# Eight-core encoder layer: sum of squares two units behind its projection, five unit banks, branch A's loads amid the projections

### Which function is being tuned?

```python
h = rms_norm(x, g_mix)
proj = h @ w_in                                  # (N, S, 8960)
qa, ka, va, qb, kb, vb, qm, gate_logits = jnp.split(proj, split_at, axis=-1)
qa, ka = rms_norm(qa, gq_a), rms_norm(ka, gk_a)  # over each head's 64 channels
oa = banded_attention(qa, ka, va, ...)           # |i-j| <= 128, ALiBi, sink
qb, kb = rms_norm(qb, gq_b), rms_norm(kb, gk_b)  # over 128 channels
ob = dilated_attention(qb, kb, vb, ...)          # dilations 1, 4, 16
mh = rms_norm(mem, g_mem); mk, mv = jnp.split(mh @ w_mem_kv, 2, axis=-1)
om = memory_attention(rms_norm(qm, gq_m), rms_norm(mk, gk_m), mv)
gates = jax.nn.sigmoid(gate_logits + b_gate)
x = x + jnp.sum(gates * (branches @ w_branch), axis=2) @ w_out
x = x + jnp.square(jax.nn.relu(rms_norm(x, g_mlp) @ w_up)) @ w_down
```

### What was edited?

The sum of squares of unit u stands behind the projection of unit u + 2 (`PLAG`), with four buffers of squares for two, and rstd and the final product follow it at the same distance. Units use five banks (0, 1, 2, 3, 6); of the transposes, rows 0 to 3 alternate between banks 6 and 7 and all later rows use bank 7. TensorE does the first two v units of branch B behind the last two projections. The loads of A's keys, its two tables and the first two query blocks are issued by SyncE in the projections, at unit 125 (in the block qb0), and the zeroing of the query buffers moves from VectorE to GpSimd there. Several SBUF buffers change places so that the buffers of A are free at that time.

```diff
@@ -169,7 +167,7 @@
-        sqb = ring("sqb", 2, [128, TT], BF16, 90, 1)
+        sqb = [place("sqb%d" % i, [128, TT], BF16, (90, 91, 186, 187)[i]) for i in range(4)]
...
@@ -190,14 +188,14 @@
-        oM = ring("oM", 2, [128, 4, TT], BF16, 174, 4)
-        PT = ring("PT", 4, [128, 512], BF16, 185, 1)
-        E = ring("E", 2, [128, 512], BF16, 189, 1)
-        rA = ring("rA", 2, [128, QTA], F32, 191, 1)
-        oA = ring("oA", 2, [128, 4, QTA], BF16, 193, 2)
-        vst = ring("vst", 2, [128, 4, 512], BF16, 197, 4)
-        qtm = ring("qtm", 2, [128, 4, TT], BF16, 90, 4)
-        rM = ring("rM", 2, [128, TT], F32, 106, 2)
+        PT = ring("PT", 4, [128, 512], BF16, 174, 1)
+        E = ring("E", 2, [128, 512], BF16, 178, 1)
+        rA = ring("rA", 2, [128, QTA], F32, 180, 1)
+        oA = ring("oA", 2, [128, 4, QTA], BF16, 106, 2)
+        vst = ring("vst", 2, [128, 4, 512], BF16, 90, 4)
+        oM = ring("oM", 2, [128, 4, TT], BF16, 185, 4)
+        rM = ring("rM", 2, [128, TT], F32, 193, 2)
+        qtm = ring("qtm", 2, [128, 4, TT], BF16, 197, 4)
...
@@ -239,23 +237,24 @@
-        pair_of = {}
-        seen = {}
+        PLAG = 2
+        pair_of, quad_of = {}, {}
+        seen, seen4 = {}, {}
...
-            pair_of[ui] = seen.get(ui % 2)
-            seen[ui % 2] = ui
+            pair_of[ui], quad_of[ui] = seen.get(ui % 2), seen4.get(ui % 4)
+            seen[ui % 2] = seen4[ui % 4] = ui
...
-        for ui in range(NU + 1):
+        for ui in range(NU + PLAG):
...
-            if ui >= 1 and units[ui - 1].kind == "f":
+            if ui >= PLAG and units[ui - PLAG].kind == "f":
...
-                n_fin[ui - 1] = k
+                n_fin[ui - PLAG] = k
...
@@ -296,6 +295,9 @@
+        UB = (0, 1, 2, 3, 6)
+        AT_A = 125
+        N_QA = max(sst_n[ui] for ui in f_units if units[ui].out in ("KA", "QA")) + 1
...
@@ -308,7 +310,10 @@
-            return bank[ui % 4]
+            return bank[UB[ui % 5]]
+
+        def bank_x(j):
+            return bank_t[6 + j % 2 if j < 4 else 7]
...
@@ -318,7 +323,6 @@
-            bk = 6 + j % 2
...
@@ -326,23 +330,23 @@
-                te.wait_ge(s_hT, j - 1)
+                te.wait_ge(s_hT, j - 1 if j < 5 else j)
...
-                i = te.transpose(out=bank_t[bk][:, kc, :], in_=xn[j % 2][:, kc * 128:(kc + 1) * 128], identity=ident[:])
+                i = te.transpose(out=bank_x(j)[:, kc, :], in_=xn[j % 2][:, kc * 128:(kc + 1) * 128], identity=ident[:])
...
-            for ui in range(NU + 1):
+            for ui in range(NU + PLAG):
...
-                    if ui >= 4:
-                        te.wait_ge(s_fin, n_fin[ui - 4])
+                    if ui >= 5:
+                        te.wait_ge(s_fin, n_fin[ui - 5])
...
@@ -353,7 +357,9 @@
-                ur = ui - 1
+                else:
+                    pe_v(ui - NU)
+                ur = ui - PLAG
...
@@ -361,8 +367,8 @@
-                              rhs=sqb[ur % 2][:], start=True, stop=True).then_inc(s_ss, 1)
-                for what, j in hook_at.get(ur, ()):
+                              rhs=sqb[ur % 4][:], start=True, stop=True).then_inc(s_ss, 1)
+                for what, j in hook_at.get(ui - 1, ()):
...
@@ -387,13 +393,13 @@
-            for ui in range(NU + 1):
+            for ui in range(NU + PLAG):
...
-                    if pair_of[ui] is not None:
-                        ac.wait_ge(s_ss, n_ss[pair_of[ui]])
-                    ac.activation(out=sqb[0][:], in_=bank_u(ui)[:, :], func=AF.Square).then_inc(s_sqA, 1)
-                ur = ui - 1
+                    if quad_of[ui] is not None:
+                        ac.wait_ge(s_ss, n_ss[quad_of[ui]])
+                    ac.activation(out=sqb[ui % 4][:], in_=bank_u(ui)[:, :], func=AF.Square).then_inc(s_sqA, 1)
+                ur = ui - PLAG
...
@@ -415,7 +421,7 @@
-            ve.tensor_tensor(out=dst, in0=bank_t[6 + j % 2],
+            ve.tensor_tensor(out=dst, in0=bank_x(j),
...
@@ -435,18 +441,18 @@
-            for ui in range(NU + 1):
+            for ui in range(NU + PLAG):
...
-                        if pair_of[ui] is not None:
-                            ve.wait_ge(s_ss, n_ss[pair_of[ui]])
+                        if quad_of[ui] is not None:
+                            ve.wait_ge(s_ss, n_ss[quad_of[ui]])
...
-                        ve.tensor_tensor(out=sqb[1][:], in0=cpb[:], in1=cpb[:], op=ALU.mult).then_inc(s_sqD, 1)
+                        ve.tensor_tensor(out=sqb[ui % 4][:], in0=cpb[:], in1=cpb[:], op=ALU.mult).then_inc(s_sqD, 1)
...
@@ -488,6 +494,11 @@
+                if ui == AT_A:
+                    gp.wait_ge(s_proj, last_of["mv"] + 1)
+                    for i in range(2):
+                        gp.memset(qtz[i][0:64, :, 1, :], 0.0).then_inc(s_zero, 1)
+                        gp.memset(qtz[i][64:128, :, 0, :], 0.0).then_inc(s_zero, 1)
...
@@ -512,9 +523,11 @@
-            for ui in range(1, NU + 1):
-                ur = ui - 1
+            for ui in range(PLAG, NU + PLAG):
+                ur = ui - PLAG
...
+                if ui == AT_A:
+                    sp_load_a()
...
@@ -524,7 +537,7 @@
-                for what, t in hook_at.get(ur, ()):
+                for what, t in hook_at.get(ui - 1, ()):
...
@@ -533,7 +546,7 @@
-        fillA, rest = paced(96, NA + LAG + NM + LAG, NA + NM - 4)
+        fillA, rest = paced(96 - PLAG, NA + LAG + NM + LAG, NA + NM - 4)
...
@@ -568,6 +581,8 @@
+            else:
+                te.wait_ge(s_fin, n_fin[max(ui for ui in range(NU) if UB[ui % 5] == k)])
...
@@ -595,7 +610,7 @@
-            kf = 0
+            kf = PLAG
...
@@ -604,6 +619,8 @@
+                        te.wait_ge(s_fin, N_FIN - 1)
+                    if i == 1:
...
@@ -668,8 +685,6 @@
-            ac.wait_ge(s_stg[0], 16 * (N_STG // 2))
-            ac.wait_ge(s_stg[1], 16 * (N_STG // 2))
...
@@ -692,14 +707,11 @@
-            ve.wait_ge(s_proj, NU)
-            ve.wait_ge(s_xnP, 32)
-            ve.wait_ge(s_stg[0], 16 * (N_STG // 2))
-            ve.wait_ge(s_stg[1], 16 * (N_STG // 2))
-            for i in range(2):
-                ve.memset(qtz[i][0:64, :, 1, :], 0.0).then_inc(s_zero, 1)
-                ve.memset(qtz[i][64:128, :, 0, :], 0.0).then_inc(s_zero, 1)
-            kf = 0
+            for i in range(NSST):
+                ve.wait_ge(s_sst[i], 16 * len(range(i, N_SST, NSST)))
+            for kf in range(PLAG):
+                dve_v(kf)
+            kf = PLAG
...
@@ -740,11 +752,11 @@
-        def sp_a():
+        def sp_load_a():
...
-                sy.wait_ge(s_sst[i], 16 * len(range(i, N_SST, NSST)))
+                sy.wait_ge(s_sst[i], 16 * len(range(i, N_QA, NSST)))
...
-            sy.wait_ge(s_proj, NU)
+            sy.wait_ge(s_proj, last_of["mv"] + 1)
...
@@ -752,9 +764,14 @@
-            kf = 0
+            sp_load_qz(1)
+
+        def sp_a():
+            for kf in range(PLAG):
+                sp_v(kf)
+            kf = PLAG
...
-                if i % 12 == 0 and i // 12 + 1 < NQA:
+                if i % 12 == 0 and 2 <= i // 12 + 1 < NQA:
...
@@ -832,6 +849,8 @@
+            for i in range(2):
+                sy.wait_ge(s_stg[i], 16 * (N_STG // 2))
...
```

### Where does the old version spend its time?

The page is one execution under the profiler, slowest core; times in us unless marked ns, Lnnn a source line. Parts: engine busy times, 40 slices in busy tenths (PEclk is TensorE's granted clock), DMA queues, the critical chain, the costliest instruction groups (busy, mean ns, idle before and its releaser), DMA issues.

```text
span 2948.9 us, 44569 instructions; the slowest of 8 cores (2923.2 to 2948.9 us)
## 1 busy us (share of the span) xinstructions
PE 2564.5 (87%) x13515; PEld 1229.9 (42%) x13780; DVE 1384.7 (47%) x2213; ACT 1275.2 (43%) x2190; POOL 376.6 (13%) x303
## 2 busy tenths in 40 slices
PE   6889999995888879988894788876799999999998
PEld 3444333332444335544552344433244444444443
DVE  5666567774666335655564566642031231231221
ACT  5666666664777656576564122222020120120220
POOL 2111000000000001331233544430000000000000
PEclk9999999997999989999997899988899999999999
DMA  6446322224223367646774676649511011011010
GB/s 148 130 129 115 77 71 72 72 72 118 78 69 83 116 177 202 176 137 199 178 192 138 211 261 219 227 135 191 88 72 72 1 72 60 13 72 40 33 58 29
DMA packets 283331, 339.07 MB, mean 115 GB/s; under 512 B 34400, under 2 KB 244576, under 8 KB 280544
## 3 DMA queue, kind: packets, MB, share of 16 engines
q1 hardware_dynamic: 251344, 293.73, 31.3%
q0 software_dynamic: 31760, 42.47, 9.8%
HBM read 251.74 MB, written 126.88 MB: 128 GB/s over the span
## 4 chain that ended last, share of the span: by engine, by line
PE 73%; ACT 8%; issue 6%; DVE 5%; DMA 5%; another core or an unknown queue 1%; POOL 1%; SPq 0%; ACTq 0%; DVEq 0%; POOLq 0%
PE p_b L1479 15%; PE p_b L1467 15%; PE p_b L349 11%; PE p_b L994 9%; PE p_b L1317 6%; PE p_b L1330 4%; PE p_b L572 4%; PE p_b L363 2%; PE p_b L1090 2%; ACT t_E L681 1%; DMA t_wt<-w_in 1%; DVE t_cpb L447 1%; ACT t_lnb L402 1%; ACT t_lnb L405 1%
## 5 line engine op out<-in xcount | busy, mean ns | idle before, releaser
L349 PE MATMUL p_b<-t_hT,t_wt 128*128 128x512 bf16 x2063 | 493.8, 380 | 16.7 <-DVE t_hT L418 9.6
L1489 ACT ACTIVATE t_rl<-p_b 128x512 f32<-128x512 f32 x256 | 152.8, 597 | 753.7 <-PE p_b L1467 750.3
L1479 PE MATMUL p_b<-t_wdn,t_upT 128*128 128x512 bf16 x2007 | 447.6, 383 | 35.4 <-DMA t_wdn<-w_down 18.7
L1467 PE MATMUL p_b<-t_h2Tt,t_wup 128*128 128x512 bf16 x2007 | 443.0, 380 | 36.8 <-DMA t_h2Tt<-sH2T 31.2
L994 PE MATMUL p_b<-t_hT,t_wt 128*128 128x512 bf16 x1474 | 353.6, 384 | 21.6 <-ACT t_tgb L1004 11.9
L1501 DVE TENSOR_TENSOR t_upT<-t_rl 128x512 bf16<-128x512 f32 x256 | 177.2, 692 | 306.9 <-ACT t_rl L1489 306.9
L1479 PEld LDWEIGHTS p_b<-t_wdn,t_upT 128*128 128x128 bf16 x2048 | 200.9, 98 | 282.1 <-issue 46.0
L1467 PEld LDWEIGHTS p_b<-t_h2Tt,t_wup 128*128 128x128 bf16 x2048 | 200.6, 98 | 277.8 <-issue 37.7
L349 PEld LDWEIGHTS p_b<-t_hT,t_wt 128*128 128x128 bf16 x2112 | 197.3, 98 | 256.6 <-issue 44.3
L1509 DVE TENSOR_TENSOR t_x<-p_b,t_x 128x512 f32<-128x512 f32 x64 | 44.2, 691 | 432.8 <-PE p_b L1479 432.8
L994 PEld LDWEIGHTS p_b<-t_hT,t_wt 128*128 128x128 bf16 x1536 | 143.9, 99 | 165.2 <-issue 27.2
(11 more groups left out here) (128 smaller groups left out, 3074.2 us busy)
## 6 DMA issues: line engine op xcount, KB each, us to landing
y<-t_x SPq DMA_DIRECT2D x16, 2048.0 KB, 6.6
sGT<-t_gob SPq DMA_DIRECT2D x192, 128.0 KB, 5.2
t_gT<-sGT SPq DMA_DIRECT2D x8, 3072.0 KB, 17.7
t_wt<-w_in POOLq DMA_DIRECT2D x17, 1024.0 KB, 13.5
t_xt<-x SPq DMA_DIRECT2D x32, 512.0 KB, 7.5
t_x<-x SPq DMA_DIRECT2D x8, 2048.0 KB, 9.1
t_x<-y SPq DMA_DIRECT2D x8, 2048.0 KB, 7.7
sVB<-t_vst SPq DMA_DIRECT2D x24, 512.0 KB, 3.0
```

Source lines behind the costliest of these rows:

```text
L349: i = te.matmul(a[:, :], lhsT=w[:, kc, u.col:u.col + 128], rhs=src[:, kc, :], start=(kc == 0), stop=(kc == 7))
L1467: ins = te.matmul(bank[u % 3][:, :], lhsT=wup[:, kc, c * 128:(c + 1) * 128], rhs=h2Tt[t % 2][:, kc, :], start=(kc == 0), stop=(kc == 7))
L1479: ins = te.matmul(bank[4 + half][:, :], lhsT=upT[:, c, s * 128:(s + 1) * 128], rhs=wdn[:, c, half * 512:(half + 1) * 512], start=(c == 0), ...
L1489: ac.activation(out=rl[u % 2][:], in_=bank[u % 3][:, :], func=AF.Relu).then_inc(s_rl, 1)
```

### How fast was the old version?

| what | value |
|---|---|
| time, median of 3 runs | 3240.69 us |
| shortest and longest of them | 2954.66 and 3247.04 us |
| profiled execution: its time, its span | 2949.91 us, 2948.9 us |
| PE (TensorE) busy | 2564.5 us, 87% |
| DVE (VectorE) busy | 1384.7 us, 47% |
| ACT (ScalarE) busy | 1275.2 us, 43% |
| POOL (GpSimd) busy | 376.6 us, 13% |
| PE waited before L349 (unit matmuls), whole run | 16.7 us |
| share of TensorE in the chain that ended last | 73% |

### What was expected?

TensorE was taken to set the pace in the projections, where the change acts. From the shortest run before, 2954.7 - 53 - 28 + 10 + 3 gave about 2887 us, range 2860 to 2925.

### Did it help?

Run time went down by 1.0%.

The changed kernel takes 0.9899 of the time before, 95% interval 0.9879 to 0.9918: 2921.67, 2922.27 and 2924.97 us against 2951.13 to 2954.66 before. Some executions of either kernel are slower (up to 3249.59 us) at a lower clock on the cores of one die or both, and all times, ratios and traces in this document are of executions, or of a die, without that. The gain is 30 us, 1%, where 68 were forecast.

What follows compares the result with a forecast made beforehand.

Steps and rivals of the forecast that it cites:

- the term for the first 250 us: Tiles at the start: transpose stalls of 29 us roughly cancel what the distance wins there, counted as +3 us.
- the stalls of the single transpose bank: First 250 us: transposes wait for VectorE's 1.21 us product, three stalls of about 1.2 us in each of eight tiles, 29 us.
- the gap before branch A: End of the projections: TensorE idles 28.8 us; matmuls after it run at half the pace, 2 us to be saved.
- Steady units: Long run of 192 units: a pair needs 3.86 us instead of 4.41, so 96 pairs save about 53 us.
- The stall of the early loads: Middle of the qb0 units: stores of six small buffers queue behind branch A's loads, 8 to 10 us, once.
- Start of branch A: End of the projections: early keys and queries leave 3 us of the 28.8 us idle, saving 26 us plus 2.

### Why was the prediction wrong?

The forecast was a gain of 68 us, 2887 us; the gain is 30 us (0.9899), at about 2923 us. The step that failed is the term for the first 250 us: it said that the stalls of the single transpose bank, put at 29 us, "roughly cancel" what the longer distance wins, for a net loss of 3 us. It put at nothing what the longer distance does to the short v units. That stage lost 26.6 us (265.5 to 292.1 us up to the first store of qb0), 2 of them mere shift.

**The main cause of the small gain: two costs in the tile stage, 38 us together, that took back more than the distance won there.** First, a row's transpose waits for VectorE's 1.21 us product of the row before it. This product stood behind a unit's result, which itself waits for a sum of squares that TensorE takes just ahead of that row's transpose. With that product alone moved ahead of the result, same banks and same distance, the stage fell from 292.1 to 272.8 us and the kernel by 19 us. Second, the distance of two pushes the sums of squares of the last k units in among four v units of 0.61 us each; TensorE waits there for one result after the other, is busy 1.63 of 4 us, and the 7 us after it run at a granted clock of 0.52, in the main its level of 1.2 GHz. With, on top of the product's new place, the distance set to one for three units around the v units only, the stage fell to 254.4 us, its mean clock rose from 0.940 to 0.989, and the kernel fell by another 19 us, to 2884.51. Its waits fell by 6.7 us and its time at the lower clock by 25.7 us, so the clock is the greater part of this second cost. With both costs out the stage is 11 us shorter than before the change. The two costs are measured one after the other and are not independent: with distance one in the whole stage and the product left in its place, going back to four unit banks and two transpose banks won only 8.6 us (275.3 to 266.7 us).

Point by point:

- Transposes: the mechanism was right, the size was given as 29 us and measured as 19.3. The distance was implicitly credited with 26 us in that stage; with both costs out the stage won 11.
- The slow clock was left out for this stage, though the prediction used it for the gap before branch A. The mean clock of the stage went from 0.990 to 0.945. It does not come from the waits at the transposes: with distance one and 18.2 us of those waits it stood at 0.992. The page "TensorE: Matmul & The Clock Gate" of the Trainium skill describes, under "A second HAM failure mode: psum-queue depth-cycling", a clock that oscillates when TensorE idles briefly and often between groups of matmuls. This trace agrees: on the slowest core the clock fell seven times in the tiles, where no wait is longer than 1.64 us.
- Steady units: a gain of 53 us was forecast. With the loads issued elsewhere, the 31 units of qb0 and the 160 units after them took 60.1 + 312.4 us against 65.1 + 352.6, a gain of 45. The mechanism held, a pair takes 3.88 us for 4.41. About half of the missing 8 us is that the 4.41 was taken for all 192 units, while in qb0, whose results take VectorE 0.75 us for 1.07, a pair took only 65.1 / 15.5 = 4.20. The other half is in the 160 units, where the mean gain of a pair was (352.6 - 312.4) / 80 = 0.50 us for the 0.55 of the pair that was read.
- The stall of the early loads: 8 to 10 us forecast, 10.03 us measured, and 10.3 for the stage with the slow matmuls behind it. With the loads issued 62 units later, where no store of a small buffer is due, it was gone and the kernel 9 us faster. The page "DMA: Bandwidth & Descriptors" of the Trainium skill says under "Queues, rings and completion order" that a DMA engine takes the descriptors of a ring in their order, though a later one may finish first. The trace fits that: the store issued behind the loads landed after 13.9 us, the median of 14 stores around it being 2.5. It fits as well that store and loads shared the DMA engines; no run separates the two.
- Start of branch A: 28 us forecast. From the last store to the first score matmul it was 25.3 us and is -2.0 us (mean of the cores), 27.3 us less, of which 2 are the shift, so nearly that much came. But branch A itself, first to last score matmul, takes 254.8 us for 248.7, with one v unit fewer in it (71 for 72); TensorE's waits there for ScalarE's exponentials before score matmuls are 20.9 us for 12.9 (core 0). So some 6 us of the gain were given back. That the moved v unit used to cover these waits is a guess; it was read from two traces and not tried.
- The 3.1 us in the stages behind were not looked into; single cores differ there by 20 us.

### What carries over to other kernels?

When work is put at a longer distance to hide latency, look at the stretch with the shortest units: the same number of chains falls into less time there, and a distance that is right in the long run can be wrong for three units. Where a bank is no longer doubled, the one that empties it must do so first, ahead of work that waits for something else. An early load belongs where the stores behind it on its queue have the most slack, not merely where its engine is idle.

### What did the runs show of the hardware?

On the slowest core of the changed kernel, TensorE's granted clock fell to its lower level seven times in the tiles, where no wait is over 1.64 us: in the first of them it was busy 1.63 of 4 us ahead of the fall, then ran about 7 us at 0.52, in which one matmul followed another after 0.42 to 0.43 us, for 0.215 at the upper level. By contrast, with distance one in the tiles, 18 waits of up to 1.3 us before transposes, 18.2 us in all, with full-length units between them, left the mean clock of the stage at 0.992, and the window from 60 to 200 us at 1.00. And after the one wait of 10.03 us eight matmuls took 3.57 us for 1.89.
